# Second layer's attention: the output product's first half block by block between the head pairs

### What is the reference?

```
h    = rms_norm(x, mix_norm)
proj = h @ w_in                                  # 12 query heads + 4 memory query heads, 64 wide
k, v = shared_kv(x)                              # 4 KV heads, k normed per head
main = moba_attention(proj[..., :768], k, v)     # one block of 256: causal softmax attention
mem_out = memory_attention(proj[..., 768:], mem) # 256 memory tokens
x = x + concatenate([main, mem_out], -1) @ w_out
x = x + moe_swiglu(rms_norm(x, ffn_norm))        # top 2 of 8 experts
```

### What does the change do?

- The attention's flips and outputs have banks 6 and 7 alone; output n takes the bank of its pair's second flip.
- Banks 4 and 5 become accumulators for the first half of the output product. It is issued block by block (`out_block(k)`, 6 products each): blocks 0 to 3 behind the outputs of pairs 2 to 5, blocks 4 and 5 ahead of the outputs of pairs 6 and 7, blocks 6 and 7 at the end.
- The halves of its weights are made by ScalarE and VectorE, those of `win1b` earlier than before.
- VectorE copies the output of pair n-1 ahead of the maxima of pair n+2.
- The flips of keys and of the first queries are issued inside the input product's second half (`win1b(0)`), at blocks 3 and 6.

```diff
-                    p = unit(pe, (tag, "O", n), PB[2 * n % len(PB)])
+                    p = unit(pe, (tag, "O", n), PB[(2 * n + 1) % len(PB)])
...
-            pe.wait_ge(S("kv_rows"), 1)
-            p = unit(pe, "kvT", 6)
...
+            def keys_and_queries(k):
+                if k == 3:
+                    kv_flips()
+                if k == 6:
+                    q_pairs(0, (7, 6))
...
-            lg, fl, ou, ng = attention("a1", A1_HEADS, lambda h: h < 12, PB1, PT1, ((0, 1, 2, 3), (6, 7, 4, 5)))
-            win1b(0)
-            q_pairs(0, (7, 6))
+            lg, fl, ou, ng = attention("a1", A1_HEADS, lambda h: h < 12, PB1, PT1, ((0, 1, 2, 3), (6, 7)))
+            win1b(0, keys_and_queries)
...
+            def out_block(k):
+                if k == 0:
+                    item("wout1a")
+                    acc1.extend(unit(pe, ("wout1", 0, m), 4 + m) for m in range(TM))
+                if k % 2 == 0:
+                    pe.wait_ge(S("wout1_lo"), k // 2 + 1)
+                pe.wait_ge(S("a1_ct"), k + 1)
+                for m in range(TM):
+                    last = three(acc1[m][:, :], [HTHL[:, x, k, m * P:(m + 1) * P] for x in range(2)],
+                                 [w_[:, k * 512:(k + 1) * 512] for w_ in w1], k == 0, k == KT - 1)
+                    if k == KT - 1:
+                        ready(last, ("wout1", 0, m))
             for n in range(ng):
                 fl(n)
...
+                if n + 2 >= ng:
+                    out_block(n - 2)
                 ou(n)
-            wide("wout1a", "wout1", 0, (0, 1), (0, 1), (HTHL[:, 0], HTHL[:, 1]), "wout1",
-                 lambda k: pe.wait_ge(S("a1_ct"), k + 1))
+                if 2 <= n and n + 2 < ng:
+                    out_block(n - 2)
+            for k in range(ng - 2, KT):
+                out_block(k)
...  GpSimd
-            for c in range(2):
-                out_weights("wout1a", c * PART, PART).then_inc(S("wout1_lo"), 1)
             root("kvh", 1, hss[:, 0:8], hrs[:, 0:8], HD)
-            for c in range(2, 4):
-                out_weights("wout1a", c * PART, PART).then_inc(S("wout1_lo"), 1)
...  ScalarE
+            for c in range(4):
+                weights_hi("win1b", "win1", c)
             act.wait_ge(S("rs_kv"), 1)
             kv_out("kv", 2, lambda m: KVR[:, m], lambda m: VKV[:, m])
             for c in range(4):
-                weights_hi("win1b", "win1", c)
+                weights_hi("wout1a", "wout1", c)
...
+            q_pairs_out(1)
             win1_out(1, 0)
-            q_pairs_out(1)
...  VectorE
+            for c in range(4):
+                weights_lo("win1b", "win1", 1, c)
             for m in range(TM):
                 read_out(dve, ("kv", m))
-            head_norm([(heads_of(KVR.rearrange("p a b -> p (a b)")), 8)], 8, "kvh", 0, sq1, "kv_rows")
-            for c in range(4):
-                weights_lo("win1b", "win1", 1, c)
+            r = heads_of(KVR.rearrange("p a b -> p (a b)"))
+            head_norm([(r, 8)], 8, "kvh", 0, sq1, None)
+            for c in range(2):
+                weights_lo("wout1a", "wout1", 0, c)
+            dve.wait_ge(S("rs_kvh"), 1)
+            tt(r, r, hrs[:, 0:8].unsqueeze(2).to_broadcast([P, 8, HD]), ALU.mult).then_inc(S("kv_rows"), 1)
+            for c in range(2, 4):
+                weights_lo("wout1a", "wout1", 0, c)
...
+                if n >= 1:
+                    o_out("a1", n - 1, A1_HEADS)
                 if n + 2 < ng:
                     maxima("a1", n + 2, ca, A1_HEADS)
-                if n >= 1:
-                    o_out("a1", n - 1, A1_HEADS)
                 if n == 0:
                     q_pairs_out(2)
                     q_squares(1, 1, "q1b")
                 if n + 2 < ng:
                     normalise("a1", n + 2, PB1, ca)
```

More of the change, by code:

```diff
@@ L779, in _, with kv_flips, win1b @@
                 wide("win1a", "win1", 0, (m,), (m,), (HTHL[:, 0], HTLO1), "win1")
-            pe.wait_ge(S("kv_rows"), 1)
-            p = unit(pe, "kvT", 6)
[L783 to L789, removed]
+            def kv_flips():
+                pe.wait_ge(S("kv_rows"), 1)
+                p = unit(pe, "kvT", 6)
+                for i in range(2):
+                    for m in range(TM):
+                        last = transpose(p[:, i * T + m * P:i * T + (m + 1) * P], KVR[:, m, i * P:(i + 1) * P])
+                ready(last, "kvT")
+            def win1b(m, ahead=None):
+                wide("win1b", "win1", 1, (m,), (4 + m,), (HTHL[:, 0], HTLO1), "win1", ahead)
+            def keys_and_queries(k):
[3 more added lines that the diff above has]
+                    q_pairs(0, (7, 6))
             def q_pairs(h, banks):
@@ L813, in _ @@
                 read_out(pe, ("mkT", 1, m))
+            w1 = weight_halves("wout1a")
+            acc1 = []
+            def out_block(k):
[5 more added lines that the diff above has]
+                pe.wait_ge(S("a1_ct"), k + 1)
+                for m in range(TM):
+                    last = three(acc1[m][:, :], [HTHL[:, x, k, m * P:(m + 1) * P] for x in range(2)],
+                                 [w_[:, k * 512:(k + 1) * 512] for w_ in w1], k == 0, k == KT - 1)
+                    if k == KT - 1:
+                        ready(last, ("wout1", 0, m))
             for n in range(ng):
@@ L822, in _ @@
                     q_pairs(1, (4, 5))
+                if n + 2 >= ng:
+                    out_block(n - 2)
                 ou(n)
-            wide("wout1a", "wout1", 0, (0, 1), (0, 1), (HTHL[:, 0], HTHL[:, 1]), "wout1",
-                 lambda k: pe.wait_ge(S("a1_ct"), k + 1))
+                if 2 <= n and n + 2 < ng:
+                    out_block(n - 2)
+            for k in range(ng - 2, KT):
+                out_block(k)
+            item_done["wout1a"] = item_done["wout1a_hi"] = units[("wout1", 0, TM - 1)]
             wide("wout1b", "wout1", 1, (0,), (2,), (HTHL[:, 0], HTHL[:, 1]), "wout1b", None, 0)
```

### Where does the old version spend its time?

How to read it: one execution, slowest core, us unless ns; L and a number is a source line. 1 busy time by engine, 2 the same in 40 slices (tenths; PEclk the granted TensorE clock), 3 DMA queues, 4 the chain that set the end, 5 groups by cost and what they waited for, 6 DMA issues and landing times.

```text
span 1501.4 us, 20764 instructions
## 1 busy us (share of the span) xinstructions
PE 1458.6 (97%) x7843; PEld 1229.1 (82%) x7843; DVE 1199.4 (80%) x1235; ACT 975.4 (65%) x949; POOL 115.0 (8%) x136
## 2 busy tenths in 40 slices
PE   7999999999979999999999999999999999999997
PEld 4788799998858888888888888888888888888886
DVE  6983555555885798898898888889989889888987
ACT  4414454444464777877777787777777778777775
POOL 1841300000631000000000000000000000000000
PEclk9999999999999999999999999999999999999999
DMA  8434654443435599999999999999999999999992
GB/s 237 132 50 175 251 212 176 161 141 119 162 113 193 208 361 374 342 358 361 342 358 366 374 333 358 373 334 355 374 337 357 369 373 330 358 376 335 353 377 92
DMA packets 193088, 425.95 MB, mean 284 GB/s; under 512 B 14002, under 2 KB 23088, under 8 KB 192944
## 3 DMA queue, kind: packets, MB, share of 16 engines
q1 hardware_dynamic: 192736, 425.23, 79.2%
q10 hardware_dynamic: 304, 0.06, 0.0%
HBM read 421.67 MB, written 1.05 MB: 282 GB/s over the span
## 4 chain that ended last, share of the span: by engine, by line
PE 90%; DVE 4%; ACT 2%; issue 1%; SPq 1%; POOL 0%; ACTq 0%; DMA 0%; DVEq 0%; POOLq 0%
PE bank L418 75%; PE bank L440 3%; PE bank L865 2%; PE bank L483 2%; DVE w_lo L1760 1%; PE bank L877 1%; PE bank L687 1%; PE bank L522 1%; SPq L1001 1%; PE bank L577 1%; PE bank L663 1%; PE bank L446 1%; PE bank L618 1%; ACT w_hi L1488 0%; PE bank L559 0%
## 5 line engine op out<-in xcount | busy, mean ns | idle before, releaser
L1934 DVE TENSOR_TENSOR w_lo<-ring,w_hi 128x2048 fp32r<-128x2048 f32 x342 | 779.8, 2289 | 101.0 <-ACT w_hi L1488 100.4
L1488 ACT ACTIVATE w_hi<-ring 128x2048 fp32r<-128x2048 f32 x342 | 651.7, 1917 | 127.2 <-PE bank L418 124.2
L418 PE MATMUL bank<-w_hi,xg_hl 128*128 128x512 f32 x1792 | 557.1, 392 | 0.0
L418 PEld LDWEIGHTS bank<-w_hi,xg_hl 128*128 128x128 f32 x1792 | 332.8, 188 | 67.3
L418 PE MATMUL bank<-w_lo,xg_hl 128*128 128x512 f32 x896 | 349.4, 390 | 0.0
L418 PE MATMUL bank<-w_hi,at_hl 128*128 128x512 f32 x896 | 277.5, 391 | 0.0
L418 PEld LDWEIGHTS bank<-w_lo,xg_hl 128*128 128x128 f32 x896 | 168.2, 188 | 35.7
L418 PEld LDWEIGHTS bank<-w_hi,at_hl 128*128 128x128 f32 x896 | 167.0, 188 | 34.0
L418 PE MATMUL bank<-w_lo,at_hl 128*128 128x512 f32 x448 | 174.5, 389 | 0.0
L1810 DVE TENSOR_TENSOR fpart_hl<-ring,fpart_hl 128x1024 fp32r<-128x1024 f32 x66 | 80.6, 1224 | 80.7 <-ACT fpart_hl L1398 80.5
L418 PE MATMUL bank<-ht_hl,fpart_hl 128*128 128x256 f32 x1056 | 130.9, 287 | 2.9 <-DVE work L1853 2.9
(11 more groups left out here) (248 smaller groups left out, 1205.1 us busy)
## 6 DMA issues: line engine op xcount, KB each, us to landing
ring<-in_l_moe_w_gate SPq DMA_DIRECT2D x58, 2048.0 KB, 7.9
ring<-in_l_moe_w_up SPq DMA_DIRECT2D x57, 2048.0 KB, 7.8
ring<-in_l_moe_w_down SPq DMA_DIRECT2D x56, 2048.0 KB, 7.8
ring<-in_l_ffn_w_gate SPq DMA_DIRECT2D x5, 2048.0 KB, 8.8
ring<-in_l_ffn_w_up SPq DMA_DIRECT2D x5, 2048.0 KB, 8.0
ring<-in_l_ffn_w_down SPq DMA_DIRECT2D x5, 2048.0 KB, 7.7
ring<-in_l_w_in SPq DMA_DIRECT2D x4, 2048.0 KB, 8.8
ring<-in_l_w_out SPq DMA_DIRECT2D x4, 2048.0 KB, 8.0
```

Of the source, the lines that this page charges most:

```text
L418: last = mm(p, lhsT=xs[a], rhs=ws[b], start=start and q == 0, stop=stop and q == 2, **kw)
L1488: ac(w_hi(n), at(e_slot(q) * SLOT + j * HALF, HALF), ACT.Copy).then_inc(S("hi"), 1)
L1934: tt(LO[e_slot(q)][:, j * HALF:(j + 1) * HALF], at(e_slot(q) * SLOT + j * HALF, HALF), w_hi(n).bitcast(fp), ALU.subtract).then_inc(S("lo"), 1)
```

### How long did it take before?

| | us |
|---|---|
| median of 3 runs | 1499.51 |
| profiled execution, its own time | 1503.08 |
| span of its profile | 1501.4 |
| TensorE products, busy | 1458.6 (97%) |
| VectorE, busy | 1199.4 (80%) |
| ScalarE, busy | 975.4 (65%) |
| GpSimd, busy | 115.0 (8%) |

### What was predicted before the run?

The prediction took VectorE's output copy to gate the attention's turns and VectorE's fixed order to bound the tail behind. Its terms, +11 us in the attention and -4 us ahead, sum to +7 us: 1506.5 us, range 1501.5 to 1509.5.

### What happened to the run time?

Change in run time: +0.77%.

The changed kernel takes 1511.28 us (median of 4 runs, 1510.93 to 1512.98) against 1499.91 us before, a ratio of 1.0077 with a 95% interval of 1.0065 to 1.0090: 11.4 us more. The forecast had been 1506.5 us, with a range up to 1509.5.

What follows compares the result with a forecast made beforehand.

Steps and rivals of the forecast that it cites:

- sign: Whole kernel: slower by over 0.2% at chance 0.78, within 0.2% at 0.12, faster by over 0.2% at 0.10.
- mechanism: Second layer's attention: second flip of pair n+1 waits for output n's copy, behind scaling of pair n+2; turn about 5.8 us.
- six longer turns of the attention: Second layer's attention: six turns of 1.8 us more each, about +11 us.
- 4 us gained ahead of it: Ahead of the attention: weight halves off GpSimd and earlier flips remove waits of 1.68 and 1.50 us, about -4 us.
- nothing gained behind it: Behind the attention: VectorE's fixed order takes 15.2 us to the residual, so shortening TensorE's 16.62 us buys about 0.
- The rival cause: Attention, rival in the copy-order experiment: blocks lengthen turns, which stay near 6 us, time near 1511 us; no chance given.
- its 1.8 us: Attention: extra time per turn, from 3.98 us (435.81 to 439.79) to about 5.8 us, taken for all six turns.

### Why was the forecast right in sign and mechanism, and too small by four microseconds?

The forecast was a sum: some 11 us lost in six longer turns of the attention (a turn is the work from one pair's flips to the next pair's), 4 us gained ahead of it, nothing gained behind it, 7 us in all, or 1506.5 us and at most 1509.5. Measured were 11.4 us (1511.28 against 1499.91 us, ratio 1.0077).

**The main cause: the copy of each attention output came to gate the next pair's flips from behind the scaling.** With flips and outputs on two PSUM banks, the second flip of pair n+1 needs the bank of output n, which VectorE copies out only after it has scaled pair n+2; and that scaling waits for logits which TensorE issues behind the flips of pair n. This makes a closed chain through three engines of 5.8 us, where a turn had taken 4.0, and the attention took 45.3 instead of 32.5 us. That was forecast, and it held: with the copy alone moved ahead of the scaling, the turns fell to 4.1 us, the attention to 33.0 us, and the kernel to 1500.66 us beside 1500.65 us for the kernel before on that chip. The rival cause, that the blocks of the output product in between delay the flips, fell: with all eight blocks put behind the attention the turns stayed at 5.8 us and more, and the kernel took 1514.3 us. The blocks between the pairs bring nothing even without the loop: with the copy moved the kernel is 4.9 us slower than with attention and output product as before and only the rest of the change kept (1500.66 against 1495.8 us).

**The gain ahead of the attention** was forecast at 4 us and is 3.7 us up to the first flips. By itself (attention and output product as before, the rest of the change kept) it makes the kernel 4.85 us faster: 1495.8 us, ratio 0.9964. Of that, by the traces, 3.7 us lie ahead of the attention and 1.5 us at its end, where the kernel before ran some 3 us at half clock.

**That the shorter tail of TensorE buys nothing** was also right. From the last output to the flips for the next norm are 16.4 us before and 16.0 us in the changed kernel, though six of eight blocks, 8 us of products, had left. Behind the last output VectorE goes through 15 us of weight halves and zeros before it adds the residual which those flips need; TensorE waited 3.75 us for it. With only the first residual moved ahead of the three halves of expert weights, the gap was gone, 12.1 us were left, and the ratio fell from 1.0077 to 1.0037.

**The step that failed: TensorE's operations were costed at their durations of before, and all six turns at the price of one.** Two terms came out too small by it.

The stretch behind the attention was forecast at no change. It became 2.2 us longer: 0.4 us were gained up to the flips for the next norm, and 2.6 us were lost from there to the last residual. Behind the wait of 3.75 us the granted clock was 0.50, 1.2 instead of 2.4 GHz; eight flips took 2.05 instead of 1.03 us and 24 products 7.34 instead of 5.70. With idle products put into TensorE's gaps the clock stayed at 1.00 and they took 1.04 and 5.70 us again.

The attention was forecast at 11 us more and took 12.8. Its six turns lost 13.4 us. Some 1.3 us of that were the clock's: the third turn took 7.1 us with TensorE at half clock, and 5.8 with fewer idle products in the gaps, which kept the clock up there. Another 1.3 us were not: the forecast read its 1.8 us off one turn in the middle, while the first lost 2.6 us and the last two, at full clock, 2.1 each. The end of the attention was half a microsecond shorter than before, only because the kernel before had lost 1.5 us to the clock there.

With 0.3 us less gained ahead of the attention, these are the four microseconds between the sum of 7 and the 11.3 us of the traces. The Trainium skill has the rule on its page "TensorE: Matmul & The Clock Gate" (Part 1): the default state is the throttled one, the activity monitor's rate is 4/8 or 8/8 and nothing between, and activity releases the throttle; its section "HAM oscillation — how this bites in real kernels" tells of waits between groups of products that throw the engine back each time round. The traces agree: 0.50 and 1.00 are the levels that last, and the falls named here stand behind the gaps of 2.99 and 3.75 us. What stays open is the clock's share in the whole time: with idle products the runs scattered too much (1507 to 1521 us) to show it, the idle products cost time themselves, and the routing stage behind took anything from 16.1 to 20.0 us in the profiled executions.

### What carries over to other kernels?

When accumulators take banks from a rotation, write down for each bank who reads it last and where that read stands in its engine's list: a read one place further down, behind work that depends on the next turn, closes a loop, and the period of that loop, not any engine's busy time, becomes the price of a turn. Before moving work off an engine's tail, look for a second engine whose fixed order is just as long there; here it was VectorE, and 8 us of products off TensorE moved the next flips by 0.4 us. When one turn is priced for all, read the first and the last ones too. And where a change opens gaps on TensorE, cost its work behind them at both clock levels.

### What did the runs show of the hardware?

- TensorE's clock can stay low while the engine works. With all blocks behind the attention the granted clock was 0.50 from 441 to 455 us, and TensorE was busy for 9.81 of these 14 us. With a block in each turn it was 1.00 from 439 to 464 us in the changed kernel, but with the same blocks and only VectorE's residual moved it was at half again from 454 to 457 us, so a block in each turn is no guarantee.
- VectorE's low halves of 128x1024 took 1.2 to 3.4 us each in the kernel before, where GpSimd made halves of its own beside it: of the four from 401 us on, the three that met GpSimd's work took 2.1 to 3.4 us, and the last, with GpSimd idle, 1.21 us. In the changed kernel, where GpSimd makes none, they all took about 1.2 us. The Trainium skill, "SBUF — State Buffer", section "SBUF: two separate sides", says that the two engines share one pair of ports as an exclusive lock, also for a VectorE operation with two SBUF inputs against a GpSimd operation that reads SBUF; the traces agree: each of the three ends 1.1 us behind the GpSimd operation that was under way when it started.
